# Inverting the chunk triangles of a gated delta network in blocks of 32 rows instead of 64, with five quarter projections later in TensorE's order

## The chip, the cores and the metric

The kernel runs on the eight cores of one Trainium2 chip. Each core has a matrix engine (TensorE, in the profile PE, its weight loads PEld), three engines for vectors (VectorE or DVE, ScalarE or ACT, GpSimd or POOL) and a queue engine for transfers (SP). They run side by side and meet at semaphores. The metric is the time of one execution in microseconds on the slowest core. The kernel before was timed three times: 934.88 us in the median, 934.48 and 935.88 at the ends.

## What is computed

One layer of a hybrid decoder runs for a prompt of 1024 tokens and for eight sample sequences of 8 tokens each. It holds an mLSTM branch, a gated delta branch with eight heads, a feed-forward block and a few gated sums. The change is in the gated delta branch, of which this is the core:

```python
a_mat = m_kk + jnp.eye(L, dtype=m_kk.dtype)
sol = lax.linalg.triangular_solve(a_mat, rhs, left_side=True, lower=True, unit_diagonal=True)
w_v, w_k = sol[..., :DV], sol[..., DV:]
def step(S, inp):
    wv, wk, qkx, qd, kd, gl = inp
    u = wv - jnp.einsum('bhld,bhde->bhle', wk, S)
    o = jnp.einsum('bhld,bhde->bhle', qd, S) + jnp.einsum('bhlj,bhje->bhle', qkx, u)
    S = S * gl[..., None, None] + jnp.einsum('bhld,bhle->bhde', kd, u)
    return S, o
```

For each head and each chunk of tokens a unit lower triangular matrix `a_mat` is inverted. A scan over the chunks then carries the state S.

## The kernel before

Every core computes all heads over all tokens, in chunks of 128: eight of the prompt and one of a sample, nine in all. At the end each core does the output stage for its own 128 prompt tokens and 8 sample tokens.

The middle of the program, the function `gated_delta`, goes head by head. While head h is prepared, the scan of head h-1 runs, and the key and value projections of head h+1 are computed. What each engine does in a head, and in which order, is written out by hand in tables of names (`TURN` for heads 0 to 6, `LAST_TURN` for head 7, `AFTER_TURN` for the last scan). All engines take their work strictly in the order of their table. The names that matter here, with the lines of the profile:

- `k.g.q` and `v.g.q` (L1161): quarter q of the projection of the next head, third g of the tokens, six products of 344 columns each. I call one of them a projection quarter.
- `r.c`, `u.c`, `s.c` (L1187, L1190, L1192): the three products of the scan for chunk c. They form a chain: r on TensorE, its eviction on VectorE (L1579), u on TensorE, its eviction on ScalarE (L1398), s on TensorE, its eviction on VectorE (L1591), the next r.
- `z.l.t` and `e.l.t`: level l of the inversion, for third t of the nine chunks (three chunks). Blocks of 8 rows are inverted row by row on VectorE. Levels 3 to 6 then join inverted blocks of 8, 16, 32 and 64 rows in pairs. In a level, `z` (L1303, for level 6 L1292) multiplies the decays by the inverse so far, VectorE evicts it into the tile `z` (L1680, L1675), `e` (L1305, L1295) multiplies that by the transposed inverse, ScalarE evicts it into `inv_t` (L1488, L1481), and for levels 3 and 4 `t` on VectorE (L1685) transposes `inv_t` into `inv` for the next level. `turn.t` (L1290) does that on TensorE before level 6. `identity` on GpSimd (L1126) writes ones into the tile `z` ahead of a level. One such `z` or `e` of one level and third is called a slot below.
- `spread` and `first_t` (L1662, L1667) put the inverted blocks of 8 into `inv_t` and transpose them, once a head.
- `gram` (L1284) multiplies the keys of a new head and is its first step. `conv`, `silu`, `norm`, `bc` belong to the convolution, activation, norm and decays of the next head.

A float32 product is two passes of TensorE, so a slot of six products is 12 `MATMUL` instructions in the trace. In levels 3 to 5 the 128 rows of a chunk are taken as two blocks of 64, at places (0, 0) and (64, 64) of the array:

```python
for b in range(2):
    r, q = slice(b * HB, b * HB + HB), slice(c * L + b * HB, c * L + b * HB + HB)
    out = bank[r, i * HB // 2:(i + 1) * HB // 2].rearrange("p (m s) -> p m s", s=s)
```

The results of slots go through three banks of the matrix engine's memory in turn (`PB`), those of the scan through two (`SC`), and those of the projections through two (`PJ`). A step that takes a bank waits until the eviction of the step three (or two) before it is done.

## Time and profile before

| | |
|---|---|
| Median of three runs | 934.88 us (934.48 to 935.88) |
| Profiled execution | 933.73 us, span of its slowest core 932.0 us (core 7) |
| Spans of the eight cores | 925.9 to 932.0 us |
| Busy in the span: PE, PEld | 881.4 us (95%), 816.1 us (88%) |
| Busy in the span: DVE, ACT, POOL | 420.4, 401.5, 133.1 us (45, 43, 14%) |
| Mean granted clock of TensorE, core 7 | 0.975 |
| Projections of the heads (L1161) | 1152 products |
| Inversion levels 3 to 5 (L1303 and L1305) | 1728 passes, 35.8 and 35.9 us |

The profile is of one execution. Busy time of TensorE counts an instruction from its start to the arrival of its result, so neighbours overlap and a busy engine is not one at its peak. The granted clock is a share of full speed: 1.00 is 2.4 GHz, 0.50 is 1.2 GHz. The heads run from about 214 us to 668 us of the span, the output stage after that.

### The profile page before, as it was taken

How to read it: one execution, taken by the hardware profiler on the slowest of the kernel's cores; microseconds unless marked ns; L12 is line 12 of the kernel's file. 1: busy time of each engine (PE TensorE's matmuls, PEld its weight loads, DVE VectorE, ACT ScalarE, POOL GpSimd, SP SyncE). 2: the span in 40 equal slices, each digit the busy share in tenths (PEclk: the TensorE clock that was granted, in tenths of full speed). 3: DMA queues.
4: the chain of work that ended last, by engine and by line, in shares of the span. 5: the costliest groups of instructions: out<-in, count | busy, mean ns of one | idle time of the engine just before them, and what ended most of it. 6: DMA issues, size and time to landing. Idle time of an engine off the chain costs nothing.

```text
span 932.0 us, 18653 instructions; the slowest of 8 cores (925.9 to 932.0 us)
## 1 busy us (share of the span) xinstructions
PE 881.4 (95%) x7637; PEld 816.1 (88%) x7637; DVE 420.4 (45%) x980; ACT 401.5 (43%) x988; POOL 133.1 (14%) x190
## 2 busy tenths in 40 slices
PE   4698999889999999999999999999999999999996
PEld 2598988889799898998989999888998899999996
DVE  0877430027457375574856757465222512110004
ACT  4742442153655646657374564634426302110023
POOL 2212033112130211302113130100000010000000
PEclk9898999999899898999999999899999999999999
DMA  8111244510110101101011010071696487886780
GB/s 250 60 47 46 86 151 148 172 55 24 46 46 1 47 27 47 49 1 50 24 46 50 2 49 2 13 268 67 232 326 201 142 277 245 283 283 240 253 246 25
DMA packets 32621, 107.81 MB, mean 116 GB/s; under 512 B 3672, under 2 KB 7640, under 8 KB 32152
## 3 DMA queue, kind: packets, MB, share of 16 engines
q1 hardware_dynamic: 31368, 106.08, 34.3%
q8 instruction: 62, 1.02, 0.4%
q10 hardware_dynamic: 1168, 0.52, 0.2%
q14 instruction: 23, 0.19, 0.1%
HBM read 103.86 MB, written 2.73 MB: 114 GB/s over the span
## 4 chain that ended last, share of the span: by engine, by line
PE 84%; ACT 5%; DVE 5%; issue 3%; DMA 2%; POOL 1%; DVEq 0%; ACTq 0%; SPq 0%; POOLq 0%
PE bank L1161 19%; PE bank L1857 17%; PE bank L351 5%; PE bank L611 5%; PE bank L1236 4%; PE bank L633 4%; PE bank L1305 3%; PE bank L1303 2%; PE bank L1192 2%; PE bank L1190 2%; PE bank L1187 2%; PE bank L1210 2%; PE bank L1284 2%; PE bank L1292 1%; DMA block<-in_blocks 1%
## 5 line engine op out<-in xcount | busy, mean ns | idle before, releaser
L1161 PE MATMUL bank<-h_hi,w_lo 128*128 128x344 f32 x384 | 136.1, 355 | 0.0
L1161 PE MATMUL bank<-h_lo,w_hi 128*128 128x344 f32 x384 | 124.2, 323 | 0.0
L1161 PE MATMUL bank<-h_hi,w_hi 128*128 128x344 f32 x384 | 124.1, 323 | 0.0
L1857 PE MATMUL bank<-normed,late_block 128*128 128x136 f32 x640 | 75.1, 279 | 1.2 <-DVE normed L2172 0.7
L1857 PEld LDWEIGHTS bank<-normed,late_block 128*128 128x128 f32 x640 | 74.4, 190 | 1.8 <-DVE normed L2172 0.9
L1161 PEld LDWEIGHTS bank<-h_hi,w_lo 128*128 128x128 f32 x384 | 74.0, 193 | 1.3 <-issue 0.2
L1161 PEld LDWEIGHTS bank<-h_lo,w_hi 128*128 128x128 f32 x384 | 74.1, 193 | 0.3 <-issue 0.2
L1161 PEld LDWEIGHTS bank<-h_hi,w_hi 128*128 128x128 f32 x384 | 73.6, 192 | 0.0
L1126 POOL COPY z<-ident_block 128x96 f32<-128x96 f32 x72 | 26.3, 383 | 233.9 <-PE bank L1305 232.3
L1857 PE MATMUL bank<-u_squared,late_block 128*128 128x136 f32 x512 | 59.5, 279 | 0.0
L1857 PEld LDWEIGHTS bank<-u_squared,late_block 128*128 128x128 f32 x512 | 59.4, 190 | 0.0
L1236 PE MATMUL bank<-h_own,late_block 128*128 128x136 f32 x384 | 54.2, 281 | 0.0
L1398 ACT ACTIVATE u<-bank 128x128 f32<-128x128 f32 x72 | 20.0, 278 | 79.2 <-PE bank L1190 78.9
L1488 ACT ACTIVATE inv_t<-bank 64x96 f32<-64x96 f32 x144 | 35.1, 243 | 43.8 <-PE bank L1305 42.4
L351 PE MATMUL bank<-h_own,block 128*128 128x136 f32 (+1 forms) x384 | 47.8, 280 | 3.3 <-DMA block<-in_blocks 1.7
L2054 ACT ACTIVATE squares<-x_own 128x136 f32<-128x136 f32 x24 | 7.5, 312 | 99.0 <-DVE x_own L2186 56.7
L351 PEld LDWEIGHTS bank<-h_own,block 128*128 128x128 f32 x384 | 46.0, 189 | 3.9 <-issue 3.9
L1236 PEld LDWEIGHTS bank<-h_own,late_block 128*128 128x128 f32 x384 | 48.4, 190 | 0.5
L386 POOL TENSOR_TENSOR w_lo<-block,w_hi 128x1024 fp32r<-128x1024 f32 x16 | 38.5, 2407 | 70.4 <-ACT w_hi L381 70.4
L1353 ACT ACTIVATE pre_conv<-bank 128x344 f32<-128x344 f32 (+1 forms) x48 | 22.1, 460 | 44.7 <-PE bank L1161 44.7
L1560 DVE SCALAR_TENSOR_TENSOR keys<-pre_conv,small,keys 128x1035 f32<-128x1035 f32 x24 | 32.9, 1371 | 9.2 <-ACT keys L1367 9.1
L1305 PE MATMUL bank<-inv_t,z 64*64 64x32 f32 x864 | 35.9, 221 | 1.1 <-ACT inv_t L1488 0.9
(371 smaller groups left out, 1891.1 us busy)
## 6 DMA issues: line engine op xcount, KB each, us to landing
late_block<-in_blocks SPq DMA_DIRECT2D x130, 512.0 KB, 5.6
block<-in_blocks SPq DMA_DIRECT2D x49, 512.0 KB, 4.4
x<-in_x_cols SPq DMA_DIRECT2D x3, 1376.0 KB, 15.2
x_rows<-in_x_rows SPq DMA_DIRECT2D x8, 448.0 KB, 4.1
x_own<-in_x_cols SPq DMA_DIRECT2D x1, 544.0 KB, 7.5
out_y<-y SPq DMA_DIRECT2D x2, 272.0 KB, 2.1
state_s<-in_S SPq DMA_DIRECT2D x1, 512.0 KB, 4.6
out_S_p<-state ACTq DMA_DIRECT2D x8, 64.0 KB, 1.7
```

Of the source, the lines that this page charges most:

```text
L351: ins = pe.matmul(out, w[:, k, :], HOWN[:, k, first:first + n], start=(k == 0), stop=(k == KT - 1))
L386: eng.tensor_tensor(WLO[:, slot_of[unit]], raw[:], WHI[:, slot_of[unit]], ALU.subtract).then_inc(split_lo[unit].sem, 1)
L611: ins = pe.matmul(bank[:, 0:2 * DK], x[:, k, o], w[:, :, k, :], start=(k == 0 and i == 0), stop=(k == KT - 1 and i == 2))
L633: ins = pe.matmul(bank[:], x[i % 2][:, c, :], w[:, c, :], start=(c == 0 and j == 0), stop=(c == NP - 1 and j == 2))
L1126: pool.tensor_copy(out, src).then_inc(zid.sem, 1)
L1161: ins = pe.matmul(bank[:, 0:GW], w[:, s, k, :], x[:, k, o], start=(k == 0 and i == 0), stop=(k == KT - 1 and i == 2))
L1236: ins = pe.matmul(out, w[:, k, :], HOWN[:, k, HALO:HO], start=(k == 0), stop=(k == KT - 1))
L1305: ins = pe.matmul(out, Z[r, c, :], halves(e[r, q], s)[:, :, 1, :], start=True, stop=True)
L1353: ins = act.activation(x[:, HALO + a:HALO + a + n], src[:, 0:n], ACT.Copy)
L1488: ins = act.activation(out, src, ACT.Copy)
L1560: dve.scalar_tensor_tensor(dst[:, 0:CV_LEN], XP[j][:, i:i + CV_LEN], col("conv_w", kv_tile(h, j) * W + i), dst[:, 0:CV_LEN], ALU.mult, ALU ...
L1857: ins = pe.matmul(bank[:, 0:OWN], w[:, k, :], rhs[:, k, :], start=(start and k == 0), stop=(stop and k == KT - 1))
```

## The change

The inversion is done in blocks of 32 rows, and the tables move some names.

- **Levels 3 and 4** work at four places of the array, (0, 0), (32, 32), (64, 64) and (96, 96), with 32 rows, 32 weight columns and 16 moving columns each, where they had two places with 64, 64 and 32. A slot has 24 passes instead of 12.
- **Level 5** works at two places with 32 rows, 32 weight columns and 32 moving columns, from rows 0 and 64 to rows 32 and 96, and back. A slot keeps 12 passes.
- The inverse so far lives in two narrow tiles, `inv_t32` and `inv32`, and `z` is half as wide. Evictions of levels 3 and 4 write half of what they did, that of `e` in one ScalarE instruction instead of two. The transposes and `spread` handle a quarter.
- New is `x.t` on VectorE: once level 4 of a third is evicted, it spreads `inv_t32` into `inv_t` (384 columns, times a mask). Level 5's eviction of `e` waits for it. Level 5 and level 6 evict `z` by a multiplication with -1, level 5 in two instructions of 32 rows, level 6 into `inv` instead of `z`.
- Level 5 no longer needs `identity`: GpSimd has six such copies a head instead of nine. Three small masks are made on VectorE at the start instead of one, and four small copies on GpSimd instead of one sum.
- In `TURN`, five quarters of the value projection come later in TensorE's order (`v.0.2`, `v.1.1`, `v.1.2`, `v.1.3`, `v.2.0`), and `v.2.1` to `v.2.3` come earlier against the inversion slots. `LAST_TURN` keeps TensorE's order.

```diff
-HB = P // 2
+HB, QB = P // 2, P // 4
...
-        r.3 e.3.1 e.3.2 v.1.0 u.3 v.1.1 e.4.0 s.3 z.4.1 v.1.2 v.1.3 e.4.1 r.4 z.4.2 z.5.0 u.4 v.2.0 s.4 e.4.2
...
+        r.3 e.3.1 e.3.2 v.1.0 u.3 e.4.0 v.1.1 s.3 z.4.1 e.4.1 r.4 z.4.2 z.5.0 v.1.2 u.4 s.4 e.4.2 z.5.1 v.1.3 e.5.0
...
-        t.4.1 s.3 z.4.1 conv_k.3 t.4.2 t.5.0 r.4 conv_q z.4.2 z.5.0 t.5.1 s.4 t.5.2 z.5.1 z.5.2 r.5 z.6.0 s.5
+        t.4.1 s.3 z.4.1 conv_k.3 t.4.2 t.5.0 r.4 conv_q z.4.2 z.5.0 t.5.1 x.0 s.4 t.5.2 z.5.1 x.1 z.5.2 x.2 r.5 z.6.0 s.5
...
-            Z = sb("z", [P, NCH, HB])
+            Z, E32, D32 = (sb(n, [P, NCH, QB]) for n in ("z", "inv_t32", "inv32"))
...
-            SMB, IDB = sb("pair_mask_block", [P, LEVELS - 1 - LOW, HB // 2]), sb("ident_block", [P, HB])
+            SMB, IDB = sb("pair_mask_block", [P, LEVELS - 2 - LOW, QB // 2]), sb("ident_block", [P, QB])
+            BOB, QM = sb("block8_block", [P, QB]), sb("quadrants", [P, P // QB])
...
                             elif name == "e" and x[0] == LEVELS - 1:
-                                ins = pe.matmul(bank[0:H, half], Z[H:P, c, :], e[H:P, c * L + H:c * L + L], start=True, stop=True)
+                                ins = pe.matmul(bank[0:H, half], DM[H:P, c * L:c * L + H], e[H:P, c * L + H:c * L + L],
+                                                start=True, stop=True)
+                            elif x[0] == LEVELS - 2:
+
+                                for b in range(2):
+                                    r0, r1 = slice(b * HB, b * HB + QB), slice(b * HB + QB, b * HB + HB)
+                                    o = slice(i * QB, i * QB + QB)
+                                    if name == "z":
+                                        ins = pe.matmul(bank[r1, o], AT[r0, c * L + b * HB + QB:c * L + b * HB + HB], D32[r0, c, :],
+                                                        start=True, stop=True)
+                                    else:
+                                        ins = pe.matmul(bank[r0, o], Z[r1, c, :], E32[r1, c, :], start=True, stop=True)
                             else:
                                 s = 1 << x[0]
-                                for b in range(2):
-
-                                    r, q = slice(b * HB, b * HB + HB), slice(c * L + b * HB, c * L + b * HB + HB)
-                                    out = bank[r, i * HB // 2:(i + 1) * HB // 2].rearrange("p (m s) -> p m s", s=s)
+                                for b in range(P // QB):
+
+                                    r = slice(b * QB, b * QB + QB)
+                                    out = bank[r, i * QB // 2:(i + 1) * QB // 2].rearrange("p (m s) -> p m s", s=s)
                                     if name == "z":
-                                        ins = pe.matmul(out, AT[r, q], halves(DM[r, q], s)[:, :, 0, :], start=True, stop=True)
+                                        ins = pe.matmul(out, AT[r, c * L + b * QB:c * L + b * QB + QB], halves(D32[r, c, :], s)[:, :, 0, :],
+                                                        start=True, stop=True)
                                     else:
-                                        ins = pe.matmul(out, Z[r, c, :], halves(e[r, q], s)[:, :, 1, :], start=True, stop=True)
+                                        ins = pe.matmul(out, Z[r, c, :], halves(E32[r, c, :], s)[:, :, 1, :], start=True, stop=True)
...
-                        for b in range(2):
-                            r = slice(b * HB, b * HB + HB)
-                            out = third(e, t)[r].rearrange("p (c b m two s) -> p c b m two s", c=3, b=2, two=2, s=s)[:, :, b, :, 1, :]
-                            src = PB.bank(slot)[r, 0:3 * HB // 2].rearrange("p (c m s) -> p c m s", c=3, s=s)
-                            ins = act.activation(out, src, ACT.Copy)
-                        ins.then_inc(PB.took(slot), 1)
+                        if l == LEVELS - 2:
+                            act.wait_ge(spread.sem, spread.upto((h, t)))
+                            for b in range(2):
+                                r = slice(b * HB, b * HB + QB)
+                                ins = act.activation(chunks(third(e, t)[r])[:, :, b * HB + QB:b * HB + HB],
+                                                     chunks(PB.bank(slot)[r, 0:3 * QB], QB), ACT.Copy)
+                            ins.then_inc(PB.took(slot), 1)
+                            return
+                        out = E32[:, 3 * t:3 * t + 3, :].rearrange("p c (m two s) -> p c m two s", two=2, s=s)[:, :, :, 1, :]
+                        src = PB.bank(slot)[:, 0:3 * QB // 2].rearrange("p (c m s) -> p c m s", c=3, s=s)
+                        act.activation(out, src, ACT.Copy).then_inc(PB.took(slot), 1)
...
-                dve.tensor_tensor(SMB[:], SM[:, 0:LEVELS - 1 - LOW, 0:HB // 2], SM[:, 0:LEVELS - 1 - LOW, HB // 2:HB],
-                                  ALU.add).then_inc(blk.sem, 1)
+                dve.tensor_reduce(SMB[:], SM[:, 0:LEVELS - 2 - LOW, :].rearrange("p l (q x) -> p l x q", x=QB // 2), AX_X,
+                                  ALU.add)
+                dve.tensor_reduce(BOB[:], BO[:].rearrange("p (q x) -> p x q", x=QB), AX_X, ALU.add)
+                dve.tensor_reduce(QM[:], ident[:].rearrange("p (q x) -> p q x", x=QB), AX_X, ALU.add).then_inc(blk.sem, 1)
...
-                        dve.tensor_tensor(e[:].rearrange("p (c b i) -> p c b i", b=NB8, i=S8),
-                                          X8[:].unsqueeze(2).to_broadcast([P, NCH, NB8, S8]),
-                                          chunks(BO[:], S8).unsqueeze(1).to_broadcast([P, NCH, NB8, S8]), ALU.mult).then_inc(dch.sem, 1)
+                        n = QB // S8
+                        dve.tensor_tensor(E32[:].rearrange("p c (b i) -> p c b i", i=S8),
+                                          X8[:].unsqueeze(2).to_broadcast([P, NCH, n, S8]),
+                                          chunks(BOB[:], S8).unsqueeze(1).to_broadcast([P, NCH, n, S8]), ALU.mult).then_inc(dch.sem, 1)
                         dve.wait_ge(dch.sem, dch.next())
                     elif name == "first_t":
-                        dve.transpose(DM[:], e[:]).then_inc(dm.sem, 1)
+                        dve.transpose(D32[:].rearrange("p c x -> p (c x)"), E32[:].rearrange("p c x -> p (c x)")).then_inc(dm.sem, 1)
...
-                        if l < LEVELS - 1:
+                        if l < LEVELS - 2:
                             dve.wait_ge(zid.sem, zid.upto((h,) + x))
                         dve.wait_ge(PB.full(slot), PB.nth(slot))
                         if l == LEVELS - 1:
-                            dve.tensor_tensor(Z[H:P, 3 * t:3 * t + 3, :], chunks(PB.bank(slot)[H:P, 0:3 * H], H),
-                                              times(SM[H:P, l - LOW, :], 3), ALU.mult).then_inc(PB.took(slot), 1)
+                            dve.tensor_scalar(chunks(third(DM, t)[H:P])[:, :, 0:H], chunks(PB.bank(slot)[H:P, 0:3 * H], H),
+                                              -1.0, None, ALU.mult).then_inc(PB.took(slot), 1)
+                            return
+                        if l == LEVELS - 2:
+                            for b in range(2):
+                                r = slice(b * HB + QB, b * HB + HB)
+                                ins = dve.tensor_scalar(Z[r, 3 * t:3 * t + 3, :], chunks(PB.bank(slot)[r, 0:3 * QB], QB),
+                                                        -1.0, None, ALU.mult)
+                            ins.then_inc(PB.took(slot), 1)
                             return
                         out = Z[:, 3 * t:3 * t + 3, :].rearrange("p c (m two s) -> p c m two s", two=2, s=s)[:, :, :, 0, :]
                         mask = SMB[:, l - LOW, :].rearrange("p (m s) -> p m s", s=s)
-                        dve.tensor_tensor(out, PB.bank(slot)[:, 0:3 * HB // 2].rearrange("p (c m s) -> p c m s", c=3, s=s),
-                                          mask.unsqueeze(1).to_broadcast([P, 3, HB // (2 * s), s]), ALU.mult).then_inc(PB.took(slot), 1)
+                        dve.tensor_tensor(out, PB.bank(slot)[:, 0:3 * QB // 2].rearrange("p (c m s) -> p c m s", c=3, s=s),
+                                          mask.unsqueeze(1).to_broadcast([P, 3, QB // (2 * s), s]), ALU.mult).then_inc(PB.took(slot), 1)
                     elif name == "t":
                         l, t = x
                         dve.wait_ge(PB.took(("e", h, l - 1, t)), PB.nth(("e", h, l - 1, t)))
-                        dve.transpose(third(DM, t), third(e, t)).then_inc(dm.sem, 1)
+                        dve.transpose(D32[:, 3 * t:3 * t + 3, :].rearrange("p c x -> p (c x)"),
+                                      E32[:, 3 * t:3 * t + 3, :].rearrange("p c x -> p (c x)")).then_inc(dm.sem, 1)
+                    elif name == "x":
+                        t = x[0]
+                        dve.wait_ge(PB.took(("e", h, LEVELS - 3, t)), PB.nth(("e", h, LEVELS - 3, t)))
+                        n = P // QB
+                        dve.tensor_tensor(third(e, t).rearrange("p (c q x) -> p c q x", c=3, x=QB),
+                                          E32[:, 3 * t:3 * t + 3, :].unsqueeze(2).to_broadcast([P, 3, n, QB]),
+                                          QM[:].unsqueeze(1).unsqueeze(3).to_broadcast([P, 3, n, QB]), ALU.mult).then_inc(spread.sem, 1)
```

TensorE, heads 1 to 6, from chunk 4's first product `r.4` to its last, `s.4`, before the change:

```order
L1187 MATMUL bank<-state,keys 128x128
L1303 MATMUL bank<-inv,decays 64x32 x12
L1190 MATMUL bank<-r,inv_t 128x128
L1161 MATMUL bank<-h_hi,w_lo 128x344
...
L1192 MATMUL bank<-u,k_decayed 128x128
L1305 MATMUL bank<-inv_t,z 64x32 x6
L1303 MATMUL bank<-inv,decays 64x32 x6
L1305 MATMUL bank<-inv_t,z 64x32 x6
```

A projection quarter (its further rows left out) stands between `u.4` and `s.4`. The same place with the change; lines L1189, L1192, L1194 are now r, u, s, L1316 and L1319 levels 3 and 4, L1305 and L1308 level 5, L1163 the projection:

```order
L1189 MATMUL bank<-state,keys 128x128
L1316 MATMUL bank<-inv,decays 32x16 x12
L1305 MATMUL bank<-inv,decays 32x32 x6
L1163 MATMUL bank<-h_hi,w_lo 128x344
...
L1192 MATMUL bank<-r,inv_t 128x128
L1194 MATMUL bank<-u,k_decayed 128x128
L1319 MATMUL bank<-inv_t,z 32x16 x12
L1305 MATMUL bank<-inv,decays 32x32 x6
```

The quarter moved ahead of `u.4`, so `u.4` and `s.4` now stand next to each other.

TensorE a little further on, from the first `turn` to the first product of the key norms, before the change:

```order
L1290 MATMUL bank<-ident,inv_t 64x64 x3
L1305 MATMUL bank<-inv_t,z 64x32 x12
L1190 MATMUL bank<-r,inv_t 128x128
L1292 MATMUL bank<-inv,decays 64x64 x3
L1290 MATMUL bank<-ident,inv_t 64x64 x6
L1192 MATMUL bank<-u,k_decayed 128x128
L1210 MATMUL bank<-pre_conv,ones 128x345
```

And with the change (L1292 is now the turn, L1294 is `z` of level 6, and of a projection quarter only the first row stands here):

```order
L1292 MATMUL bank<-ident,inv_t 64x64 x3
L1163 MATMUL bank<-h_hi,w_lo 128x344
...
L1308 MATMUL bank<-inv_t,z 32x32 x12
L1192 MATMUL bank<-r,inv_t 128x128
L1294 MATMUL bank<-inv,decays 64x64 x3
L1292 MATMUL bank<-ident,inv_t 64x64 x3
L1163 MATMUL bank<-h_hi,w_lo 128x344
...
L1292 MATMUL bank<-ident,inv_t 64x64 x3
L1194 MATMUL bank<-u,k_decayed 128x128
L1212 MATMUL bank<-pre_conv,ones 128x345
```

Two projection quarters, `v.2.0` and `v.2.1`, now stand in a stretch that had none.

## Rows read from the trace of the kernel before

**Rows 1.** The page: busy time of TensorE, and granted clock in 40 slices.
```profile
PE 881.4 (95%) x7637; PEld 816.1 (88%) x7637; DVE 420.4 (45%) x980; ACT 401.5 (43%) x988; POOL 133.1 (14%) x190
...
PEclk9898999999899898999999999899999999999999
```

**Rows 2.** Stretches of one head: us; busy (count) of five engines; PEclk; DMA.
```profile
268.70:326.80 58.10, 57.90 (x545) 52.29 (x544) 36.12 (x83) 32.45 (x88) 11.58 (x15) 0.94 0.11 39
326.80:386.50 59.70, 59.53 (x562) 54.09 (x561) 36.10 (x83) 33.09 (x90) 11.58 (x15) 0.94 0.10 29
386.50:441.40 54.90, 54.70 (x544) 49.83 (x544) 36.10 (x83) 32.43 (x89) 11.57 (x15) 1.00 0.12 41
441.40:498.00 56.60, 56.43 (x561) 51.73 (x560) 36.08 (x83) 32.95 (x90) 11.57 (x15) 1.00 0.09 31
```

**Rows 3.** Timeline of TensorE, first key products of a head: start, us, line, form.
```profile
268.74 0.83 PE L1284 MATMUL bank<-keys 128*128 128x128 f32 x6
```

**Rows 4.** Short stretches around falls of the granted clock; columns as in rows 2.
```profile
249.70:256.50 6.80, 6.80 (x22) 4.65 (x20) 0.36 (x1) 2.73 (x5) 0.00 (x0) 0.50 0.36 143
304.30:307.70 3.40, 3.23 (x60) 2.57 (x56) 1.24 (x4) 2.64 (x11) 2.22 (x1) 1.00 0.04 7
307.70:314.50 6.80, 6.80 (x30) 5.32 (x29) 1.42 (x4) 2.94 (x6) 0.00 (x0) 0.50 0.41 152
474.90:478.30 3.40, 3.27 (x58) 2.81 (x57) 2.06 (x7) 2.27 (x9) 1.71 (x2) 1.00 0.00 0
591.00:597.80 6.80, 6.80 (x33) 5.22 (x32) 1.42 (x4) 3.49 (x8) 0.00 (x0) 0.50 0.01 2
```

**Rows 5.** Timeline of TensorE, head 4, between two projection quarters.
```profile
475.66 0.38 PE L1192 MATMUL bank<-u,k_decayed 128*128 128x128 f32 x2
475.98 0.54 PE L1305 MATMUL bank<-inv_t,z 64*64 64x32 f32 x12
...
482.54 0.40 PE L1161 MATMUL bank<-h_hi,w_lo 128*128 128x344 f32 x1
```

**Rows 6.** Timeline of TensorE, head 4, inversion level 3.
```profile
462.03 0.89 PE L1303 MATMUL bank<-inv,decays 64*64 64x32 f32 x24
462.84 0.49 PE L1192 MATMUL bank<-u,k_decayed 128*128 128x128 f32 x2
463.26 0.54 PE L1305 MATMUL bank<-inv_t,z 64*64 64x32 f32 x12
463.63 0.52 PE L1303 MATMUL bank<-inv,decays 64*64 64x32 f32 x12
464.08 0.43 PE L1161 MATMUL bank<-h_hi,w_lo 128*128 128x344 f32 x1
464.35 0.32 PE L1161 MATMUL bank<-h_lo,w_hi 128*128 128x344 f32 x1
```

**Rows 7.** Timeline of TensorE: products at four places of the array, and whole-array ones.
```profile
714.63 0.21 PE L1905 MATMUL bank<-ident,own_rows 128*8 128x1 f32 x8
...
716.74 0.60 PE L1894 MATMUL bank<-v_rows_own,scores 128*128 128x257 f32 x2
...
729.17 0.62 PE L1899 MATMUL bank<-v_rows_s,scores 8*8 8x257 f32 x8
```

**Rows 8.** Line 1905: ns of one, min/median/max, first and last start.
```profile
L1905 PE MATMUL bank<-ident,own_rows x8: 163/167/172, 714.6 to 714.7; 128*8 128x1 f32 x8
```

**Rows 9.** Timeline of ScalarE, head 4.
```profile
468.40 0.28 ACT L1398 ACTIVATE u<-bank 128x128 f32<-128x128 f32 x1 [0.50 <-PE bank L1190]
...
470.48 1.28 ACT L1373 ACT_TABLE_LOAD   x1
...
474.93 0.28 ACT L1398 ACTIVATE u<-bank 128x128 f32<-128x128 f32 x1
```

**Rows 10.** Groups of VectorE, heads 1 to 6: busy us, mean ns.
```profile
L1685 DVE STREAM_TRANSPOSE inv<-inv_t 128x384 f32<-128x384 f32 x36 | 20.0, 569 | 5.5 <-ACT inv_t L1488 5.1
...
L1680 DVE TENSOR_TENSOR z<-bank,pair_mask_block 128x96 f32<-128x96 f32 x54 | 12.9, 248 | 6.7 <-PE bank L1303 6.7
```

25 lines of the change are left out of this document (13 added, 12 removed).

## The prediction

> **What bounds the kernel now.** I read the page first. TensorE is busy for 95% of the span, and no other engine reaches half of it [rows 1]. Busy alone doesn't show that TensorE sets the pace, so I read its timeline in head 4. There the products follow each other, and the sum of their prices explains the time. From the end of `u.3` (468.36) to the end of `s.4` (475.66 + 0.38 = 476.04, [rows 5]) TensorE does four projection quarters (six products of 0.157 us, 0.94 each), five inversion slots, four scan products (0.22 each) and enters and leaves the small places four times. With the prices found below that is 3.8 + 1.75 + 0.9 + 1.3 = 7.7 us, and 7.68 passed. So TensorE waits for nobody there, and the heads last as long as its list.
>
> Next I read the granted clock. The page has several 8s in the middle of its row [rows 1]. I cut the span where each head's first key products start [rows 3]. Heads 1 and 2 took 58.1 and 59.7 us at a mean clock of 0.94. Heads 3 and 4 took 54.9 and 56.6 us at 1.00 [rows 2]. Even heads carry one more projection for the core's own tokens, so I compare odd with odd and even with even: 3.2 and 3.1 us. The clock stands at the lower level, 1.2 GHz, for 6.8 us in four heads, at 249.7, 307.7, about 365.7 and 591.0 (heads 0, 1, 2, 6; three of the four stand in [rows 4]; the third is the 0.94 of head 2). What TensorE did ahead of the fall at 307.7 is the stretch that stands for head 4 in [rows 5]: from 475.66 to 482.54, almost 7 us, there is no projection product, only products at small places and single scan products. The 3.4 us ahead of the fall, 304.3 to 307.7, lie in that stretch of head 1 and hold 60 such passes. Head 4 has the same list and kept 1.00; its 474.9 to 478.3 begins inside the last quarter [rows 4]. So the stretch stands near an edge, and whether the clock falls depends on how the stretch lies in time.
>
> **The change, part by part.**
>
> *The slots.* Two slots in a row take 0.89 us, one takes 0.54 [rows 6]. A slot costs 0.35 where it follows another: 12 passes in six rounds of two, 58 ns a round. Leaving the whole array and coming back costs more: `s.2` ends at 463.33 and `e.3.0` at 463.80, so 0.12 above 0.35; the slot after it ends at 464.15 and the first projection product at 464.51, 0.36 against 0.16 for the next one, so 0.20 more. I call this pair a detour, 0.32 us.
>
> No row shows a place of 32 rows and 32 weight columns. The nearest are three. Four narrow products at four places (eight passes) take 0.21 us, of which one pass takes 0.17 [rows 7, 8]: their starts stand 6 to 7 ns apart. Four products of 257 columns at four places take 0.62 us, and one such product over the whole array 0.60 [rows 7]: four places do run side by side. So the lower bound of the new slot of 24 passes is 24 x 6.5 ns = 0.16 us. The upper one is the present rate of single passes, 0.35 / 12 = 29 ns, which gives 0.70. In between, six rounds of four with half the weight columns and half the moving columns would take half of 58 ns each: 6 x 29 ns, and 0.03 for the later starts, 0.20 to 0.21. I take 0.21, since the two rows with four places are of that kind. Level 5 keeps 12 passes with half the weight columns, and I price it the same. 18 slots a head x 0.14 = 2.5 us less.
>
> *The detours.* The order has 15 visits to small places in a head before and 17 after, since the moved quarters cut between slots: + 0.64 us in heads 0 to 6. `LAST_TURN` keeps its order and pays nothing.
>
> *New waits.* `s.4` now stands right behind `u.4`. The eviction of u takes 0.28 on ScalarE [rows 9], and a scan product that can't be made ready ahead takes 0.49 [rows 6]. That alone is 0.8 instead of 0.2. But ScalarE is late there: from 470.48 to 474.93 it works without a pause on a table load and three long activations, and then evicts `u.4` [rows 9]. From the eviction of `u.3` to that of `u.4` it needs 6.5 us, with narrower evictions of `e` some 0.6 less, 5.9. So `s.4` can't end before 5.9 + 0.28 + 0.49 = 6.7 us. TensorE's list from `u.3` to `s.4` is now two quarters (1.9), five slots (1.05), four scan products (0.9) and three detours (1.0), 4.9 us. It waits 1.8 us, and behind `s.4` on TensorE stands everything else. This holds in heads 1 to 6, which have a scan. The new `z.4.1`, `e.4.1` in a row (a wait for VectorE's 0.25, [rows 10]) falls within it. Bounds: 0 if ScalarE's block starts earlier, 2.5 if the wait for `e.4.1` comes on top.
>
> *Waits that go.* From 476.04 to 482.54 my list sums to 6.0 us and 6.5 passed, so about 0.5 is waiting for evictions. With `v.1.3`, `v.2.0` and `v.2.1` in between, I let it go: - 0.5.
>
> *VectorE.* Six transposes of 384 columns (0.57 each, [rows 10]) become 96 wide; a 96-wide eviction takes 0.25. That is 1.9 us less, and the three new `x` cost about 3 x 0.57 = 1.7. `x.2` stands ahead of the eviction of `r.5`. TensorE has `z.5.2`, `turn.0`, `v.2.0`, `e.5.1`, `e.5.2` between `r.5` and `u.5`, over 2 us, which hides it; without that cover it would cost 0.6 a head. VectorE and GpSimd are far from their limits, so I count nothing. The masks at the start cost at most 0.5 us once.
>
> *The clock.* In the new order no stretch without a projection quarter is longer than about 2.5 us (`v.1.1` to `v.1.2`, and, with the wait, `v.1.2` to `v.1.3`), against almost 7. I take all four falls to go: 4 x 3.15 = 12.6 us. Bounds: nothing goes, 0; or the thinner stretch around the new wait brings falls of its own, + 3.15 each.
>
> *The sum.* Heads 1 to 6: - 2.5 + 0.64 + 1.8 - 0.5 = - 0.56 each, - 3.4. Head 0: - 1.9. Head 7: - 2.5. Clock - 12.6. Together - 20.4 us. The profiled execution took 933.7, so 913.3; the median of the runs stands 1.2 above it, so **914.5 us**.
>
> **The rivals.**
>
> *The clock still falls.* For it: the falls depend on where the stretch lies, the small places now hold narrower products, and there is a new wait. Against it: heads 3 and 4 kept the clock with the same list, and the new one puts three more quarters there. Two falls left give 920.8, all four 927.1. Chance 0.20.
>
> *No gain in levels 3 and 4.* Four places might make rounds of 58 ns as two do. Then 96 slots (12 x 8) stay at 0.35: 914.5 + 96 x 0.14 = 928. Chance 0.07.
>
> *Slower, by the number of passes.* If a narrow pass costs what one costs now (29 ns a pass in a row, [rows 6]), levels 3 and 4 take 0.70 a slot, level 5 stays at 0.35: 96 x 0.49 + 48 x 0.14 = + 54, 968 us. It decides from 0.42 a slot on (17.6 ns a pass), where the 20.4 are used up. Against it stand the eight passes in 0.21 [rows 7]. The Trainium skill has this rule in "TensorEngine Tiling (Array Packing)", "Instruction Overhead": a product has an overhead of about 60 cycles, one moving column takes as long as 60, and one shouldn't split a dimension that is small already. By that page a pass would be 25 ns at 2.4 GHz and a slot 0.60, an estimate, which makes the kernel slower; the same rows of four places speak against its use across places. Chance 0.07.
>
> *Slower, by the clock.* The wait of 1.8 us ahead of `s.4`, with only narrow products around, brings a fall in all seven heads: 914.5 + 7 x 3.15 = 936.6. From seven falls on it is slower than before. Chance 0.05.
>
> *It cancels.* Some of each, within 0.2% (what a measurement of this kernel can tell from no change, 1.9 us): 0.03.
>
> **How the numbers follow.** The forecast has 0.52, with its own range 905 to 920: waits of 0 in place of 1.8 give 903.7, slots of 0.30 give 927, and I cut both. Waits that differ from mine with the clock as I say hold the remaining 0.06, on the faster side. Faster by over 0.2%: 0.52 + 0.20 + 0.07 + 0.06 = 0.85. The same: 0.03. Slower: 0.12. The range 904 to 928 leaves out the slower rivals and the edges of the others, about 0.2.
>
> **What would show it.** The granted clock of every head at 1.00 in the cut by heads. 24 passes of levels 3 and 4 following another slot within 0.21 us, and level 5's 12 as well. A gap of TensorE ahead of `s.4`, ended by ScalarE's eviction of u. Heads 3 and 4, which had no fall, shorter by about 0.6 us. I am wrong on the slots if a slot takes 0.35 or more, on the clock if heads of 58 us remain, and on the wait if `s.4` follows `u.4` within 0.8 us without a late ScalarE.

## The result and the profile after

The changed kernel takes 941.92 us in the median (939.06 to 1008.93), the kernel before, run beside it, 934.48. The ratio is **1.0067, interval [1.0044, 1.0089]**: 0.7% slower. The forecast was 914.5 with a range of 904 to 928, so it is wrong in size and in sign. The profiled execution took 939.06 us. Medians here are over all executions of a run, and ratios leave out those in which one die ran longer at a lower clock or the time was over 1.5% above the run's fastest.

The page of the changed kernel, span and totals of its slowest core, and the granted clock in 40 slices:

```profile
span 937.3 us, 20938 instructions; the slowest of 8 cores (924.1 to 937.3 us)
...
PE 880.7 (94%) x8789; PEld 807.2 (86%) x8789; DVE 410.5 (44%) x1030; ACT 385.1 (41%) x940; POOL 130.7 (14%) x169
...
PEclk9898999999998896995999999999999999999999
```

TensorE is busy for 0.7 us less than in [rows 1], and the span is 5.3 us longer. The row of the clock tells why: in the 13th to the 19th slice stand two 8s, a 6 and a 5, where [rows 1] had nothing under 8.

The cut by heads, core 5, heads 1 to 6 (us; busy and count of PE, PEld, DVE, ACT, POOL; PEclk; DMA share; GB/s), to be laid beside [rows 2]:

```profile
264.90:326.10 61.20, 59.83 (x690) 52.55 (x689) 34.78 (x89) 30.31 (x82) 11.39 (x12) 0.86 0.11 37
326.10:390.50 64.40, 63.03 (x706) 55.85 (x705) 34.79 (x89) 30.97 (x84) 11.38 (x12) 0.84 0.09 27
390.50:453.20 62.70, 61.33 (x689) 53.74 (x688) 34.78 (x89) 30.44 (x82) 11.38 (x12) 0.84 0.11 36
453.20:509.10 55.90, 54.53 (x705) 49.16 (x704) 34.72 (x89) 30.86 (x83) 11.39 (x12) 1.00 0.10 31
509.10:563.40 54.30, 52.93 (x689) 47.39 (x688) 34.72 (x89) 30.37 (x82) 11.39 (x12) 1.00 0.12 42
563.40:619.30 55.90, 52.99 (x695) 47.56 (x694) 34.71 (x89) 29.93 (x82) 9.38 (x13) 1.00 0.12 41
```

Two things are in this view. Heads that keep the clock take 54.3 and 55.9 us, where the kernel before took 54.9 and 56.6: 0.6 and 0.7 less. Heads that lose it take 61.2, 64.4 and 62.7: 6.9, 8.5 and 8.4 us more than their kind, where a fall cost 3.15 before. The same view around the falls shows the difference, in order the 6.8 us ahead of the first fall, the last 3.4 of these, the first fall, what follows it, the two other falls, and the same 3.4 us of head 4, which kept its clock:

```profile
288.60:295.40 6.80, 5.80 (x178) 5.02 (x179) 5.02 (x13) 5.14 (x14) 3.72 (x3) 1.00 0.19 45
291.95:295.35 3.40, 2.40 (x91) 1.92 (x91) 2.74 (x8) 3.37 (x6) 1.10 (x1) 1.00 0.35 76
295.40:312.50 17.10, 16.73 (x136) 12.81 (x135) 5.73 (x18) 6.30 (x18) 0.00 (x0) 0.50 0.12 47
312.50:315.90 3.40, 3.40 (x22) 2.83 (x23) 0.71 (x2) 1.53 (x4) 0.00 (x0) 1.00 0.00 0
356.80:377.30 20.50, 20.13 (x151) 16.07 (x150) 6.26 (x19) 6.78 (x19) 0.00 (x0) 0.50 0.09 38
421.70:442.20 20.50, 20.13 (x149) 15.61 (x148) 5.72 (x17) 6.37 (x19) 0.00 (x0) 0.50 0.07 26
480.20:483.60 3.40, 2.40 (x92) 1.92 (x91) 2.78 (x8) 3.37 (x6) 1.07 (x1) 1.00 0.30 84
```

The clock stands at 1.2 GHz for 17.1 and 20.5 us at a time, against 6.8 in [rows 4]. It falls 30.4 to 31.2 us after a head's first key products, where it fell 39 us after them before (307.7 - 268.7 in [rows 3, 4]). And TensorE pauses ahead of it: 2.40 of the last 3.40 us are busy, where the 3.4 us ahead of the old fall had 3.23 of 3.40. On the eight cores heads 1 to 6 have 17 such long falls, 1 to 3 a core, and two of 3.4 us. Head 0 has a fall on every core, of 17.1 or 20.5 us on four of them. The last row shows that the list alone doesn't decide: head 4 is as thin at the same place as head 1 and keeps its clock. What tells heads with one list apart is not shown by any run here.

The pauses stand in the timeline of TensorE. Head 6 kept its clock, so its times are undisturbed. The first row is two slots of level 3; the others run from `u.3` on (start, us, line, form; in brackets the idle time ahead and what ended it; in the changed file L1163 is the projection, L1189, L1192 and L1194 are r, u and s, L1316 and L1319 levels 3 and 4, L1305 level 5's z):

```profile
587.26 0.59 PE L1319 MATMUL bank<-inv_t,z 32*32 32x16 f32 x48
...
588.84 0.38 PE L1192 MATMUL bank<-r,inv_t 128*128 128x128 f32 x2
589.15 0.38 PE L1319 MATMUL bank<-inv_t,z 32*32 32x16 f32 x24
...
590.35 0.32 PE L1163 MATMUL bank<-h_hi,w_hi 128*128 128x344 f32 x1
590.50 0.38 PE L1194 MATMUL bank<-u,k_decayed 128*128 128x128 f32 x2
590.82 0.38 PE L1316 MATMUL bank<-inv,decays 32*32 32x16 f32 x24
591.60 0.38 PE L1319 MATMUL bank<-inv_t,z 32*32 32x16 f32 x24 [0.41 <-DVE z L1709]
591.90 0.49 PE L1189 MATMUL bank<-state,keys 128*128 128x128 f32 x2
592.99 0.38 PE L1316 MATMUL bank<-inv,decays 32*32 32x16 f32 x24 [0.60 <-DVE inv L1714]
593.19 0.38 PE L1305 MATMUL bank<-inv,decays 32*32 32x32 f32 x12
593.50 0.42 PE L1163 MATMUL bank<-h_hi,w_lo 128*128 128x344 f32 x1
...
594.55 0.38 PE L1192 MATMUL bank<-r,inv_t 128*128 128x128 f32 x2
595.30 0.49 PE L1194 MATMUL bank<-u,k_decayed 128*128 128x128 f32 x2 [0.37 <-ACT u L1412]
```

`v.1.1` ends at 590.67 and `v.1.2` starts at 593.50. In these 2.8 us TensorE does two scan steps and four narrow slots, and pauses for 1.01 us. The clock of the other heads falls right behind this stretch (30.4 to 31.2 us into the head; `v.1.2` starts 30.1 us into head 6).

The whole difference of the two slowest cores, from the cuts by heads: three long falls 6.9 + 8.5 + 8.4 = 23.8, one of 3.4 us in head 0 about 0.8, less the old 4 x 3.15 = 12.6, gives + 12.0. Heads 1 to 6 without falls give - 3.9. Head 0 without its fall is the same. The heads begin 1.4 us earlier on this core (212.8 against 214.2; the cores differ in that by more, in either kernel), and from head 7 on it takes 1.4 less (318.0 against 319.4). Together + 5.3, as the spans say.

### The profile page after: what moved, and what is told of

The parts are those of the page before. It is cut to its first block, busy times and chain, and to the rows that moved or that the text cites. A ratio compares the mean times of both kernels' runs of the same rounds, so it can differ in the third digit from the quotient of the medians.

```text
span 937.3 us, 20938 instructions; the slowest of 8 cores (924.1 to 937.3 us)
## 1 busy us (share of the span) xinstructions
PE 880.7 (94%) x8789; PEld 807.2 (86%) x8789; DVE 410.5 (44%) x1030; ACT 385.1 (41%) x940; POOL 130.7 (14%) x169
## 4 chain that ended last, share of the span: by engine, by line
PE 83%; DVE 6%; ACT 5%; issue 2%; DMA 2%; POOL 1%; DVEq 0%; ACTq 0%; SPq 0%; POOLq 0%
PE bank L1163 20%; PE bank L1894 17%; PE bank L349 5%; PE bank L609 5%; PE bank L1238 4%; PE bank L631 4%; PE bank L1194 2%; PE bank L1192 2%; PE bank L1189 2%; PE bank L1212 2%; PE bank L1286 2%; PE bank L1294 1%; DMA block<-in_blocks 1%; PE bank L1297 1%; DVE keys L1581 1%
## 5 line engine op out<-in xcount | busy, mean ns | idle before, releaser
L1163 PE MATMUL bank<-h_hi,w_lo 128*128 128x344 f32 x384 | 142.1, 370 | 0.0
L1163 PE MATMUL bank<-h_hi,w_hi 128*128 128x344 f32 x384 | 127.6, 332 | 0.0
L1163 PE MATMUL bank<-h_lo,w_hi 128*128 128x344 f32 x384 | 127.4, 332 | 0.0
L1163 PEld LDWEIGHTS bank<-h_hi,w_lo 128*128 128x128 f32 x384 | 76.0, 198 | 3.6 <-issue 1.3
L1163 PEld LDWEIGHTS bank<-h_lo,w_hi 128*128 128x128 f32 x384 | 76.6, 199 | 0.3 <-issue 0.2
L1163 PEld LDWEIGHTS bank<-h_hi,w_hi 128*128 128x128 f32 x384 | 76.2, 199 | 0.0
L1894 PE MATMUL bank<-u_squared,late_block 128*128 128x136 f32 x512 | 59.5, 279 | 0.0
L1238 PE MATMUL bank<-h_own,late_block 128*128 128x136 f32 x384 | 54.3, 281 | 0.0
L1128 POOL COPY z<-ident_block 128x48 f32<-128x48 f32 x48 | 23.4, 507 | 159.8 <-PE bank L1319 159.8
L1112 POOL TENSOR_TENSOR keys<-keys,pre_conv 128x1035 f32<-128x1035 f32 x8 | 19.2, 2397 | 176.1 <-ACT pre_conv L1402 176.1
L1612 DVE SCALAR_TENSOR_TENSOR state<-state,chunk_decay,bank 128x128 f32<-128x128 f32 x56 | 19.1, 341 | 44.7 <-PE bank L1194 42.2
```

The source lines that it names most:

```text
L1112: pool.tensor_tensor(k[:, 0:CV_LEN], k[:, 0:CV_LEN], TMP, ALU.mult).then_inc(unitk.sem, 1)
L1128: pool.tensor_copy(out, src).then_inc(zid.sem, 1)
L1163: ins = pe.matmul(bank[:, 0:GW], w[:, s, k, :], x[:, k, o], start=(k == 0 and i == 0), stop=(k == KT - 1 and i == 2))
L1238: ins = pe.matmul(out, w[:, k, :], HOWN[:, k, HALO:HO], start=(k == 0), stop=(k == KT - 1))
L1894: ins = pe.matmul(bank[:, 0:OWN], w[:, k, :], rhs[:, k, :], start=(start and k == 0), stop=(stop and k == KT - 1))
```

## Experiments

Theory A: the order loses the clock. It leaves a thin stretch of TensorE, one with pauses and narrow or single products, between `v.1.1` and `v.1.2`; what follows is thin too, so the clock stays low for long. Theory B: the blocks lose it, as would be so if passes of 32 rows, 32 weight columns and 16 moving columns kept too little of the array at work, wherever they stand. Each run is compared with the kernel before on the same chip, whose medians were 936.56 (the first four), 934.3 (the next four) and 934.98 (the last two).

### The order alone, the blocks alone

The kernel before with TensorE's table of the change, and the changed kernel with TensorE's table of before (of the table's four lines that differ, one is shown):

```diff
 e1_order_alone, against the kernel before
-        r.3 e.3.1 e.3.2 v.1.0 u.3 v.1.1 e.4.0 s.3 z.4.1 v.1.2 v.1.3 e.4.1 r.4 z.4.2 z.5.0 u.4 v.2.0 s.4 e.4.2
+        r.3 e.3.1 e.3.2 v.1.0 u.3 e.4.0 v.1.1 s.3 z.4.1 e.4.1 r.4 z.4.2 z.5.0 v.1.2 u.4 s.4 e.4.2 z.5.1 v.1.3 e.5.0
 ...
 e2_blocks_alone, against the changed kernel: the same with - and + exchanged
```

> The kernel before (blocks of 64 rows) with TensorE's order of the change, nothing else. With the change, all eight cores show the clock falling at about 27.5 or 30.5 us after the first key products of a head and staying low for 17 to 20 us, where before it fell at 38 us and stayed low for 6.8. Theory A, the order: the quarters v.1.2 and v.1.3 left the stretch behind v.1.1, so the stretch from v.1.1 to v.1.2 is thin and holds waits; then heads with falls near 30 us and long ones show here too, and the time is 935 to 945. Theory B, the narrow passes: four places of 32 rows with 16 columns count for less than two of 64 with 32, and only they make the stretch thin enough; then no fall near 30 us here, the old fall at 38 us gone as well since quarters stand there, heads without a fall 0.6 us longer than before (two detours), and 925 to 930 in all.

> The changed kernel with TensorE's order of before: blocks of 32 rows, but the quarters where they were. A slot following another stays at 0.21 us, so heads 1 to 6 without a fall lose up to 2.5 us of TensorE's list, less what waits eat. Theory A: the bare stretch behind s.4 is as before, so falls at about 36 to 38 us into a head come back, 6.8 us long, in four or five heads; no fall at 30. Time 920 to 927. Theory B: the narrow passes thin out the region at 20 to 34 us as well, so falls near 30 us stay and come on top of those at 38: 935 to 950.

The order alone: 983.2 us (973.63 to 1012.99), ratio 1.049 [1.0403, 1.0577], far above the 935 to 945 expected under A. Its core 0, heads 1 to 3, cut as above:

```profile
265.80:323.50 57.70, 56.11 (x545) 50.22 (x545) 35.83 (x83) 32.39 (x88) 11.86 (x15) 1.00 0.11 39
323.50:382.80 59.30, 57.71 (x560) 52.05 (x560) 35.76 (x83) 32.98 (x90) 11.84 (x15) 1.00 0.09 29
382.80:450.50 67.70, 66.11 (x546) 58.41 (x545) 35.79 (x83) 32.60 (x89) 11.85 (x15) 0.82 0.10 33
```

With wide blocks the new order is worse on both counts. Heads with their clock are 2.8 and 2.7 us longer than in [rows 2], and pause 1.6 us in each where the kernel before paused 0.2. A fall costs up to 10.0 us (67.7 - 57.7) and lasts up to 23.9. The long falls begin 31.8 to 33.1 us into a head, a little later than in the changed kernel, and the pauses ahead of `e.4.1`, `z.4.2` and `s.4` stand here too (0.43, 0.73 and 0.37 us). So the long falls don't need narrow passes, and B falls as their cause.

The blocks alone: 933.7 us (930.92 to 991.82), ratio 0.9974 [0.9958, 0.9991], between what A and B had expected. Every head from 1 to 6 has a fall on every core, at the old place (35 to 39 us into the head), of 3.4 to 10.2 us. Heads take 55.6 to 59.5. TensorE now pauses in the old thin stretch, where the kernel before didn't: core 5, head 3, 34 to 37 us into the head:

```profile
413.29 0.49 PE L1189 MATMUL bank<-state,keys 128*128 128x128 f32 x2 [0.28 <-DVE state L1612]
...
415.28 0.38 PE L1308 MATMUL bank<-inv_t,z 32*32 32x32 f32 x12 [0.52 <-DVE z L1703]
416.16 0.49 PE L1192 MATMUL bank<-r,inv_t 128*128 128x128 f32 x2 [0.50 <-DVE r L1600]
```

Heads 1 to 5 pause 1.2 to 1.9 us each in all, against 0.2 before. So part of what the narrow blocks save on TensorE goes into waits in either order, and the thinner stretch, I take it, brings the added falls, which eat most of the rest. B has that much of the truth. The two parts belong together: apart they are at + 4.9% and - 0.3%, together at + 0.7%.

### Closing the stretch with one quarter, and with unused work

```diff
 e3_quarter_between, against the changed kernel
-        r.3 e.3.1 e.3.2 v.1.0 u.3 e.4.0 v.1.1 s.3 z.4.1 e.4.1 r.4 z.4.2 z.5.0 v.1.2 u.4 s.4 e.4.2 z.5.1 v.1.3 e.5.0
+        r.3 e.3.1 e.3.2 v.1.0 u.3 e.4.0 s.3 z.4.1 v.1.1 e.4.1 r.4 z.4.2 z.5.0 v.1.2 u.4 s.4 e.4.2 z.5.1 v.1.3 e.5.0
 e4_filled, against the changed kernel
-        ... e.4.1 r.4 z.4.2 z.5.0 v.1.2 u.4 ...
+        ... e.4.1 r.4 idle z.4.2 z.5.0 v.1.2 u.4 ...
+                        elif name == "idle":
+                            pe.wait_ge(OW.took(("qb", h)), OW.nth(("qb", h)))
+                            for _i in range(4):
+                                pe.matmul(OW.bank(("qb", h))[:, 0:3 * L], IDR[:, RA + h:RA + h + 1].to_broadcast([P, P]),
+                                          third(R2H, 0), start=True, stop=True)
```

> The changed kernel with one quarter, v.1.1, moved from ahead of s.3 to between z.4.1 and e.4.1. The wait of 0.41 us ahead of e.4.1 is covered, and no stretch behind v.1.1 is longer than about 2.3 us with less waiting in it. Theory A: the falls near 30 us go, every head stays at full clock, 54 and 56 us a head, and 912 to 918 in all. Theory B: the narrow passes are thin everywhere, so falls come at other points of the region from 20 to 38 us: 930 to 940.

> The changed kernel with four products of 384 columns added on TensorE between r.4 and z.4.2 in each of heads 0 to 6, into a bank that is free there; their result is not used. They take about 0.7 us, of which 0.6 was a wait. Nothing else moves. If the falls come from how little TensorE does in that stretch (theory A, and B in this form), they go although more work is done: heads of 54.5 and 56.2 us, all at clock 1.00, 915 to 919 in all. If the falls have another cause (the core's neighbours, the number of instructions), they stay, and the time is 940 or more.

`v.1.1` two steps later: 924.31 us (919.4 to 1009.79), ratio 0.9877 [0.9838, 0.9915], above the 912 to 918 expected. The four products that nobody reads, in each of heads 0 to 6: 917.26 (915.4 to 918.66), ratio **0.9824 [0.9804, 0.9843]**, together with e7_both below the fastest of this study. More work for TensorE makes the program 23 (by the ratios) to 25 us (by the medians) faster than the changed kernel. Heads 1 and 2 of both, core 5, first with the quarter moved:

```profile
269.20:323.40 54.20, 53.07 (x689) 47.31 (x689) 35.34 (x89) 30.21 (x82) 11.40 (x12) 1.00 0.12 42
323.40:379.30 55.90, 54.78 (x705) 49.21 (x705) 35.33 (x89) 30.91 (x84) 11.39 (x12) 1.00 0.09 31
```

and then with the unused work:

```profile
262.00:316.20 54.20, 53.43 (x692) 47.79 (x691) 34.75 (x89) 30.21 (x81) 11.39 (x12) 1.00 0.14 42
316.20:372.10 55.90, 55.13 (x709) 49.71 (x708) 34.72 (x89) 30.92 (x84) 11.38 (x12) 1.00 0.11 31
```

In both no head from 1 to 6 has a fall on any core, but for one of 3.4 us at the very end of head 6 on one core of e3_quarter_between, and none with its clock is longer than in the changed kernel: the products and the quarter went into pauses that were there anyway. The products fill the wait of 0.60 us. The quarter covers the one of 0.41, and in heads 1 to 5 leaves about 0.54 ahead of `z.4.2` and 0.5 ahead of `s.4`; in head 6 they join to one (core 5, head 1 and head 6):

```profile
298.63 0.38 PE L1316 MATMUL bank<-inv,decays 32*32 32x16 f32 x24 [0.54 <-DVE inv L1714]
...
301.10 0.49 PE L1194 MATMUL bank<-u,k_decayed 128*128 128x128 f32 x2 [0.53 <-ACT u L1412]
...
575.49 0.49 PE L1194 MATMUL bank<-u,k_decayed 128*128 128x128 f32 x2 [1.14 <-ACT u L1412]
```

Head 0 tells the two apart, and is why the quarter alone missed its forecast. It has no scan, so it is thinner, and with the quarter moved it still loses its clock on all cores, for 17.1 or 20.5 us on six of them (57.5 to 59.0 us); with the unused products it takes 51.3, or 52.1 with a fall of 3.4 us on two cores.

### The same work elsewhere, and less of it

```diff
 e5_filled_elsewhere, against e4_filled: the four products 20 us later in the head
-        ... r.4 idle z.4.2 ...        ... v.2.3 e.6.0 r.7 bc.1 z.6.2 ...
+        ... r.4 z.4.2 ...             ... v.2.3 idle e.6.0 r.7 bc.1 z.6.2 ...
 e8_one_product, against e4_filled
-                            for _i in range(4):
+                            for _i in range(1):
```

> The changed kernel with the same four unused products of 384 columns as in e4_filled, but put between v.2.3 and e.6.0, some 20 us later in each of heads 0 to 6. Theory A (the clock falls because of the stretch between v.1.1 and v.1.2, so only work put there helps): falls at 30 to 31 us into a head stay as in the changed kernel, one to four a core and 17 to 20 us long, and the products cost up to 7 x 0.6 us where nothing idles: 938 to 950 us. Rival (any more work in a head keeps the clock up, wherever it stands): no falls, heads of 54.2 to 54.9 and 55.9 to 56.5 us, 917 to 922 us.

> The changed kernel with one unused product between r.4 and z.4.2 in place of four. If the clock goes by how much is executed in the stretch, a quarter of the work leaves falls in some heads of some cores: between the two, 920 to 937 us. If what mattered is only that the stretch has no long pause on TensorE (the product sits in the 0.6 us wait before z.4.2), one product does as well as four: 915 to 920 us. If one does nothing: 937 to 944 us.

Elsewhere: 956.0 us (949.44 to 966.31), ratio 1.0225 [1.0181, 1.0269]. The falls are at 30 to 31 us into the head as before, 17.1 or 20.5 us long, 22 of them in heads 1 to 6 on eight cores. The products cost the 0.7 us a head that they last (54.9 and 56.6 where the clock stays). The time is 6 us above the bound of 950: 4.9 us for the products, and on the slowest core four falls in heads 1 to 6, where the changed kernel had three, and a long one in head 0. Work helps only where it stands in the thin stretch.

One product in place of four: 940.94 (936.25 to 953.47), ratio 1.0068 [1.0035, 1.0101], the changed kernel's own time. TensorE's waits in that stretch, core 5, head 4:

```profile
462.32 0.38 PE L1319 MATMUL bank<-inv_t,z 32*32 32x16 f32 x24 [0.41 <-DVE z L1714]
463.71 0.38 PE L1316 MATMUL bank<-inv,decays 32*32 32x16 f32 x24 [0.42 <-DVE inv L1719]
466.03 0.49 PE L1194 MATMUL bank<-u,k_decayed 128*128 128x128 f32 x2 [0.37 <-ACT u L1417]
```

The wait before `z.4.2` shrank from 0.60 to 0.42 and no more. To shorten the pause a little isn't enough. Four products close it; whether the work or the missing pause counts, the two runs don't tell apart.

### The kernel before, filled at its own thin stretch

```diff
 e6_before_filled, against the kernel before (and the branch "idle" as above)
-        z.5.1 e.5.0 r.5 z.5.2 turn.0 e.5.1 e.5.2 u.5 z.6.0 turn.1 turn.2 s.5 norm_k.0 z.6.1 r.6 v.2.1 u.6 norm_k.1
+        z.5.1 e.5.0 r.5 idle z.5.2 turn.0 e.5.1 e.5.2 u.5 z.6.0 turn.1 turn.2 s.5 norm_k.0 z.6.1 r.6 v.2.1 u.6 norm_k.1
```

> The kernel before with the same four unused products between r.5 and z.5.2 of heads 0 to 6, in its own thin stretch between v.2.0 and v.2.1. Theory A: the falls at 35 to 39 us into a head, 6.8 us long and worth 3.15 us each, go; 934.5 - 4 x 3.15 = 921.9, and up to 7 x 0.5 us for what of the products lies in no idle time: 920 to 927 us. Rival (the falls of the kernel before come of something else, as a fixed timing or power): four falls a core stay, 934 to 939 us.

922.22 us (921.55 to 1004.16), ratio 0.9883 [0.9861, 0.9905]. Core 7, heads 1 and 2, against 58.10 and 59.70 in [rows 2]:

```profile
259.40:314.70 55.30, 55.27 (x549) 50.45 (x548) 36.10 (x83) 32.23 (x88) 11.59 (x15) 1.00 0.11 40
314.70:371.70 57.00, 57.00 (x565) 52.34 (x564) 36.07 (x83) 32.93 (x90) 11.59 (x15) 1.00 0.09 31
```

No fall is left in heads 0 to 6 but one of 3.4 us at the very end of head 6, on two cores. A head pays 0.4 us for the products, since it had little idle time to put them in. So the falls of the kernel before come of its thin stretch too, and are as curable, although TensorE hardly pauses there (3.23 of 3.40 us busy in [rows 4]). Filled both, the kernels stand at ratios of 0.9824 and 0.9883 to the same kernel before, each on its own chip, 5 to 6 us apart; some 3 us of these (7 x 0.4) are the fill's own cost in the kernel before. What the change is worth with the clock kept is then 2 to 5 us, the upper end by the cuts (3.9 in heads 1 to 6, up to 1.4 behind them).

### Both cures at once

`v.1.1` moved as in e3_quarter_between and the products of e4_filled together.

> The changed kernel with v.1.1 between z.4.1 and e.4.1 (e3_quarter_between) and the four unused products (e4_filled) at once. Theory A: both fill the same stretch, so nothing adds up but head 0, which loses its fall on every core (51.3 us): 914 to 918 us. Rival (the two are separate gains, 18 us and 25 us below the changed kernel): under 905 us. Against both, if the products only cost where v.1.1 already fills: 924 to 928 us.

916.95 us (914.13 to 936.71), ratio 0.982 [0.9789, 0.9851]: the same as the products alone. The two cures close the same stretch, and what was lost there can be won only once.

### Work behind the fall

```diff
 e9_filled_behind, against e4_filled
-        ... r.4 idle z.4.2 ... v.1.3 e.5.0 r.5 z.5.2 turn.0 ...
+        ... r.4 z.4.2 ...      v.1.3 e.5.0 r.5 idle z.5.2 turn.0 ...
```

> The changed kernel with the four unused products between r.5 and z.5.2, about 6 us behind the place where its clock falls. The falls should still begin at 30 to 31 us into a head. Theory A with its second part (a fall is long because the stretch behind it, 31 to 38 us into the head, is thin as well): they last 3.4 to 10.2 us in place of 17.1 to 20.5 and cost 1.5 to 4.5 us each, so that with two to six of them and up to 0.6 us a head for the products the time is 922 to 938 us. Rival (the length of a fall doesn't go by what runs behind it): 17.1 to 20.5 us each, 940 to 948 us.

940.36 us (928.22 to 954.51), ratio 0.9995 [0.9956, 1.0033]. The median is above my bound of 938 and just inside the rival's range; four of the ten executions are within the bound, the profiled one of 928.22 among them as the fastest. By the medians of all executions the ratio would be 1.006. The trace of the profiled one shows what was expected of the falls. Core 5, head 1, head 2, and the fall in head 1:

```profile
260.70:318.20 57.50, 56.13 (x692) 49.87 (x691) 34.77 (x89) 30.15 (x81) 11.39 (x12) 0.94 0.11 39
318.20:374.90 56.70, 55.33 (x710) 49.84 (x709) 34.70 (x89) 30.91 (x84) 11.39 (x12) 1.00 0.10 31
291.80:298.60 6.80, 6.43 (x66) 5.09 (x64) 2.96 (x10) 2.15 (x8) 0.00 (x0) 0.50 0.21 83
```

18 falls in heads 1 to 6 on eight cores, about as many as in the changed kernel (19), at the same place; 16 of them last 6.8 us and cost 2.6 (57.5 against 54.9), two last 20.5 and 23.9. So the length of a fall goes by what stands behind it, in this execution. The other nine took 934.7 to 954.5. The program's time is that of its slowest core, and one core with a long fall or two is enough: over the executions behind the ratios the median core has a span of 925.5 us here (916.6 to 936.4), in the changed kernel 930.1 (915.1 to 940.2). The typical core gains 4.6 us although the products cost it 4.9 (0.7 a head, as in e5_filled_elsewhere), so its falls cost an estimated 9 us less; the slowest gains next to nothing. Why a few falls still last 20 us with the same work behind them stays open.

### Two quarters moved

```diff
 e10_two_quarters, against e3_quarter_between
-        ... z.4.1 v.1.1 e.4.1 r.4 z.4.2 z.5.0 v.1.2 u.4 s.4 ...
+        ... z.4.1 v.1.1 e.4.1 r.4 v.1.2 z.4.2 z.5.0 u.4 s.4 ...
```

> The changed kernel with no work added, two quarters moved: v.1.1 between z.4.1 and e.4.1, v.1.2 between r.4 and z.4.2. Theory A: the waits of 0.41 and 0.60 us and the longest stretch without a projection quarter are covered by work that is needed anyway, also in head 0; no falls in heads 0 to 6, the heads 53.2 to 54.2 and 54.9 to 55.9 us: 909 to 917 us. Rival (the thin stretch only moves to z.4.2 to v.1.3, where the wait before s.4 stands): falls there, 920 to 940 us.

944.59 us (940.74 to 951.1), ratio 1.0094 [1.0063, 1.0125]; the rival was right on the place, and the time is 4.6 us above its range. Core 5, head 4, from the end of `v.1.2` on:

```profile
471.19 0.32 PE L1163 MATMUL bank<-h_hi,w_hi 128*128 128x344 f32 x1
471.44 0.38 PE L1316 MATMUL bank<-inv,decays 32*32 32x16 f32 x24
471.64 0.38 PE L1305 MATMUL bank<-inv,decays 32*32 32x32 f32 x12
471.94 0.49 PE L1192 MATMUL bank<-r,inv_t 128*128 128x128 f32 x2
473.57 0.49 PE L1194 MATMUL bank<-u,k_decayed 128*128 128x128 f32 x2 [1.14 <-ACT u L1412]
```

The waits of e3_quarter_between, 0.54 and 0.5 us with `v.1.2` between them, are here one wait of 1.14 us ahead of `s.4`, in every head from 1 to 6, with only slots and `u.4` in front; the heads that keep their clock take the same 54.2 and 55.9. Head 6 of e3_quarter_between has the same single wait, but with `v.1.2` right ahead of `u.4`, and has no long fall on any core. The falls come back, now at 32.4 to 34.1 us into the head and 10.2 to 17.1 us long. One quarter can't stand in two places: moving it moved the thin stretch by 2 us.

## Why the prediction was wrong

**The bound.** Right for the kernel before, where TensorE pauses 0.20 us in a head. In the changed kernel its list and its clock still set most of the time, but it pauses 1.37 us in each of heads 1 to 5 for other engines.

**The slots.** Right. Two slots in a row take 0.59 us and one takes 0.38 (48 and 24 passes), so 0.21 for a slot that follows another, as forecast; level 5's slot of 12 passes adds 0.20 (`z.4.2` ends at 593.37 above, `z.5.0` behind it at 593.57). The rival by the number of passes, at 29 ns each, is refuted: 24 passes in 0.21 us are under 9 ns each. The Trainium skill's rule of about 60 cycles a product ("TensorEngine Tiling (Array Packing)", "Instruction Overhead") would have made it 0.60; the trace disagrees for products that alternate between four places.

**The detours and the new waits.** Right in sum, misplaced in part. From [rows 2] to the cut above, TensorE's busy time in an odd head with its clock fell by 1.8 us (54.70 to 52.93; forecast - 2.5 + 0.64), and its pauses grew by 1.2 (0.20 to 1.37; forecast 1.8 - 0.5). `u.3` ends at 589.22 and `s.4` at 595.79, 6.57 us later, against a bound of 6.7 from ScalarE's chain. I had put 1.8 us of waiting ahead of `s.4`. It came as 0.41 ahead of `e.4.1`, 0.60 ahead of `z.4.2` and 0.37 ahead of `s.4`, 1.38 together. Most of it are waits on VectorE, of which I had named only the one ahead of `e.4.1`. The term of - 0.5 for old waits was too large, as there were only 0.20 us of pauses to win; the two errors all but cancel. A head is 0.6 to 0.7 us shorter, forecast 0.56. ScalarE's chain is what I had said: in head 6 it works without a pause from 590.62 on and evicts `u.4` at 594.97, 0.04 us after that product ended:

```profile
590.62 1.28 ACT L1387 ACT_TABLE_LOAD   x1
...
593.98 1.07 ACT L1391 ACTIVATE pre_conv<-keys 128x1035 f32<-128x1035 f32 x1
594.97 0.28 ACT L1412 ACTIVATE u<-bank 128x128 f32<-128x128 f32 x1
```

When the quarter moved, the pauses came to 0.54 and 0.5 or to 1.14 in one, and when the products filled the one of 0.60, nothing got longer: in these runs ScalarE's chain fixes this stretch, whatever TensorE does in it.

**Heads 0 and 7.** Missed. Head 0 was to gain 1.9 us and gained nothing: it has no `u.3` and `s.4`, and I had counted no waits there, but TensorE waits 1.30 us ahead of `z.4.2` for VectorE's transpose and 0.41 ahead of `e.4.1`. Its pauses there grew from 2.68 to 3.57 us, which is half of the miss; the other half isn't accounted for. Head 7 and what follows gave 1.4 of 2.5. Without the clock's term the sum was - 7.8 us, and - 5.3 came on the slowest core (3.9 + 1.4), an error of 2.5 us. With the clock kept in heads 1 to 6, by the unused products, 917.26 was measured, 2.8 us above the forecast.

**The clock.** This is the step that failed, in both of its halves. The term was - 12.6 us, and it came out at + 12.0. The first half is the sentence "I take all four falls to go", which rested on the length of the longest stretch without a projection quarter, 2.5 us against almost 7. The real one is 2.8 us long, so the length was right, but 1.01 us of it are pauses that I had placed elsewhere, and on either side stand few quarters. The place where I expected thin work (`v.1.2` to `v.1.3`) is not where the clock is lost in the changed kernel, but it is where it is lost once `v.1.2` is taken away. A list of what stands between two quarters is no measure of how busy TensorE is: what it waits for belongs in it. The Trainium skill, "TensorE: Matmul & The Clock Gate", "A second HAM failure mode: psum-queue depth-cycling", tells of a kernel of bf16 products in which TensorE pauses briefly between groups of products, so often that the clock goes back and forth between its levels. This trace agrees as far as short pauses go: in heads 1 to 5 of the changed kernel none is longer than 0.60 us. Pauses aren't the whole of it, since the kernel before lost its clock with next to none.

The second half is the price. The upper bound of the term was "+ 3.15 each", from falls of the kernel before, all 6.8 us long on its slowest core. The new falls last 17.1 to 20.5 us and cost 6.9 to 8.5. In the profiled execution of e9_filled_behind, work put behind the new ones cut 16 of 18 to 6.8 us and 2.6. That the old ones ended early because the quarters behind `s.5` followed them fits this, but wasn't tested by itself. I had given the rival "slower, by the clock" 0.05, because at 3.15 each it needed a fall in all seven heads. At 7 to 8 us each, three on the slowest core suffice. It was the right mechanism, and its chance was small only because its price was too low.
